# Twelve rounds of backward and forward list scheduling in the kernel's own instruction scheduler

**Profiler page.** How to read it: one execution, slowest core, us unless ns; L and a number is a source line. 1 busy time by engine, 2 the same in 40 slices (tenths; PEclk the granted TensorE clock), 3 DMA queues, 4 the chain that set the end, 5 groups by cost and what they waited for, 6 DMA issues and landing times.

```text
span 1072.4 us, 15024 instructions; the slowest of 8 cores (1064.4 to 1072.4 us)
## 1 busy us (share of the span) xinstructions
PE 992.0 (93%) x6092; PEld 466.8 (44%) x6206; DVE 499.8 (47%) x927; ACT 478.6 (45%) x640; POOL 205.9 (19%) x235
## 2 busy tenths in 40 slices
PE   1476978899999999999999999999999999999998
PEld 0233544454444444445444444444444444444443
DVE  2368786666655565644237842214421225312244
ACT  3458777687887888765226761110011110011100
POOL 1021333555434445411120000000000000000000
PEclk9568989999999999999999999999999999999999
DMA  9984367553444545920772033221042220022034
GB/s 231 296 233 118 73 115 110 99 89 51 69 60 70 83 66 81 166 51 1 235 207 49 1 60 68 40 40 20 1 89 40 40 40 1 1 40 40 1 142 172
DMA packets 24502, 90.80 MB, mean 85 GB/s; under 512 B 2672, under 2 KB 3568, under 8 KB 20976
## 3 DMA queue, kind: packets, MB, share of 16 engines
q0 software_dynamic: 16416, 53.71, 30.5%
q1 hardware_dynamic: 8016, 36.11, 9.5%
HBM read 135.14 MB, written 8.39 MB: 134 GB/s over the span
## 4 chain that ended last, share of the span: by engine, by line
PE 83%; DMA 7%; DVE 4%; ACT 3%; issue 1%; POOL 1%; SPq 0%; DVEq 0%; ACTq 0%; POOLq 0%
PE psall L1254 28%; PE psall L980 17%; PE psall L1268 14%; PE psall L1183 5%; DMA m1f<-mod 4%; PE psall L595 4%; PE psall L788 4%; PE psall L818 3%; PE psall L875 3%; DMA m2w<-mod 1%; ACT pT L791 1%; DMA wpl<-w_pl 1%; POOL qT L374 1%; PE psall L832 1%; PE psall L724 1%
## 5 line engine op out<-in xcount | busy, mean ns | idle before, releaser
L1254 PE MATMUL psall<-h2T,wu 128*128 128x512 bf16 x1379 | 303.2, 379 | 1.5
L1254 PEld LDWEIGHTS psall<-h2T,wu 128*128 128x128 bf16 x1408 | 137.7, 98 | 166.2 <-DMA wu<-w_up_p 0.3
L1257 ACT ACTIVATE sil<-psall 128x512 f32<-128x512 f32 x88 | 52.4, 596 | 338.1 <-PE psall L1254 338.1
L1258 DVE TENSOR_TENSOR actT<-psall,sil 128x512 bf16<-128x512 f32 x88 | 60.8, 691 | 234.4 <-PE psall L1254 228.5
L791 ACT ACTIVATE pT<-psall 128x1024 bf16<-128x1024 f32 x160 | 159.5, 1023 | 19.7 <-PE psall L788 19.3
L1268 PE MATMUL psall<-actT,wd 128*128 128x512 bf16 x690 | 151.7, 379 | 0.7
L1271 DVE SCALAR_TENSOR_TENSOR xacc<-psall,dotc,xacc 128x512 f32<-128x512 f32 x96 | 72.1, 751 | 80.0 <-PE psall L1268 78.5
L1268 PEld LDWEIGHTS psall<-actT,wd 128*128 128x128 bf16 x704 | 68.9, 98 | 83.1
L980 PE MATMUL psall<-hall,rg 128*128 128x512 bf16 x303 | 72.3, 380 | 1.6 <-issue 1.0
L370 POOL DMA_DIRECT2D wu<-w_up_p x22 | 11.7, 534 | 281.9 <-PE psall L1254 281.3
L796 DVE TENSOR_TENSOR pT<-pT,cmt 128x1024 bf16<-128x1024 bf16 x64 | 52.3, 817 | 25.1 <-ACT pT L791 24.7
(11 more groups left out here) (185 smaller groups left out, 1262.6 us busy)
## 6 DMA issues: line engine op xcount, KB each, us to landing
rg<-w_c POOLq DMA_DIRECT2D x60, 256.0 KB, 4.2
wu<-w_up_p POOLq DMA_DIRECT2D x22, 512.0 KB, 5.0
m1f<-mod SPq DMA_DIRECT2D x8, 1024.0 KB, 29.7
m2w<-mod POOLq DMA_DIRECT2D x16, 512.0 KB, 6.4
xacc<-xT SPq DMA_DIRECT2D x4, 2048.0 KB, 10.1
out<-xacc SPq DMA_DIRECT2D x32, 256.0 KB, 2.1
cw<-w_c POOLq DMA_DIRECT2D x6, 768.0 KB, 18.1
xsta<-xT SPq DMA_DIRECT2D x2, 2048.0 KB, 14.8
```

The lines of the kernel that those rows point to most:

```text
L1254: T.op("pe", lambda e, k=k, ab=ab: e.matmul(ps[bs + ab], lhsT=wu[us][:, ab, k, :], rhs=h2T[:, k, cc * 512:(cc + 1) * 512], start=(k == 0), ...
L1257: T.op("act", lambda e: e.activation(out=sil[si][:], in_=ps[bs], func=AF.Silu), reads=[PS(bs)], writes=[slk], tab="si")
L1258: T.op("dve", lambda e: e.tensor_tensor(out=actT[:, fi, cc * 512:(cc + 1) * 512], in0=ps[bs + 1], in1=sil[si][:], op=ALU.mult), reads=[PS( ...
```

**Old kernel.**

| what | value |
|---|---|
| median of 3 runs | 1074.23 us (1073.84 to 1075.21) |
| the profiled execution's own time | 1073.95 us |
| span of its slowest core, core 4 | 1072.4 us |
| spans of all cores | 1064.4 to 1072.4 us |
| PE busy | 992.0 us, 93% |
| VectorE, ScalarE, GpSimd busy | 499.8, 478.6, 205.9 us |
| chain that ended last | PE 83%, DMA 7%, VectorE 4%, ScalarE 3% |

**Task.**

```python
for l in range(DEPTH):                       # DEPTH = 1
    mod_x = silu(c) @ mod_w + mod_b          # six vectors per sequence
    hc = modulate(rms_norm(ctx), csh1, csc1) # 256 context tokens
    kc, vc = context keys (normed) and values
    h = modulate(rms_norm(x), sh1, sc1)
    proj = h @ w_in                          # q | k | v | pool channels | gates
    q, k = rope(rms_norm(q)), rope(rms_norm(k))
    attn = windowed attention, +-128 tokens, and all context keys, with a sink
    a = attn @ w_attn_proj
    p = multiscale_pool(pool channels) @ w_pool_proj
    x1 = x + g1 * ((sigmoid(ga) * a + sigmoid(gp) * p) @ w_out)
    h2 = modulate(rms_norm(x1), sh2, sc2)
    x = x1 + g2 * ((silu(h2 @ w_up_a) * (h2 @ w_up_b)) @ w_down)
```

**Change tried.** The greedy pass becomes a function, `forward`, that takes the priorities as an argument and returns the modelled end, the order, and each group's start, engine and cost. `backward` goes through the same graph from its end, on the engines and with the costs that the forward pass chose, in reversed order of start, and returns for each group its modelled distance from the end. `schedule` runs `forward` once on the old priorities, and then twelve times a `backward` and a `forward` whose priority is the distance from the end, longest first. In those rounds a group that needs another ScalarE function table is set back by 10 modelled us (`TABWAIT`) instead of 90 places (`TABPEN`). The order with the least modelled end is used. The operations, tiles, their addresses, buffers and what each depends on are not touched. The share factor for VectorE no longer multiplies the table cost, which only ScalarE has. The lines removed are cut here, as they stand in the function printed above.

```diff
@@ -27,6 +27,8 @@
 KB = 1024
 ABIAS = 20
 TABPEN = 90
+TABWAIT = 10
+PASSES = 12
 SHARE = 1.6
 
 
@@ -135,6 +137,120 @@
     def final_wait(self, eng, sems):
         self.finals.append((eng, sems))
 
+    def forward(self, preds, succ, pr, tabpen):
+        ng = len(self.groups)
+        left = [len(p) for p in preds]
+        rt = [0.0] * ng
+        start, used, took = [0.0] * ng, [None] * ng, [0.0] * ng
+        ready = {e: [] for e in self.ENG}
+        free = {e: 0.0 for e in self.ENG}
+        wire = 0.0
+        table = None
+        order = []
+        engs = self.engs
+
+        def swap(g, e):
+            x = self.groups[g][0].tab
+            return e == "act" and x is not None and x != table
+
+        def cost(g, e, t):
+            o = self.groups[g][0]
+            c = 1.28 if swap(g, e) else 0.0
+            own = o.alts[e][1] if o.alts else self.sums[g]
+            if e == "dve" and o.sb and free["pool"] > t + 0.3:
+                own *= SHARE
+            return c + own
+
+        def late(g, e):
+            x = self.groups[g][0].alts
+            return rt[g] + (x[e][2] if x and len(x[e]) > 2 else 0.0)
+
+        for g in range(ng):
+            if left[g] == 0:
+                for e in engs[g]:
+                    ready[e].append(g)
+        end = 0.0
+        for _ in range(ng):
+            best = None
+            for e in self.ENG:
+                if not ready[e]:
+                    continue
+                now = [g for g in ready[e] if late(g, e) <= free[e]]
+                if now:
+                    g = min(now, key=lambda x: pr[x] + (tabpen if swap(x, e) else 0))
+                    t = free[e]
+                else:
+                    g = min(ready[e], key=lambda x: (late(x, e), pr[x]))
+                    t = late(g, e)
+                c = cost(g, e, t)
+                key = (t, pr[g], c)
+                if best is None or key < best[0]:
+                    best = (key, e, g, t, c)
+            _k, e, g, t, c = best
+            for e2 in engs[g]:
+                ready[e2].remove(g)
+            free[e] = t + c
+            o = self.groups[g][0]
+            if e == "act" and o.tab is not None:
+                table = o.tab
+            start[g], used[g], took[g] = t, e, c
+            done = t + c + (0.22 if e == "pe" else 0.1)
+            near = t + c + (0.0 if e == "pe" else 0.06)
+            if o.dma is not None:
+                wire = max(wire, t + c) + o.nbytes / 290000.0
+                done = near = wire + 2.0
+            end = max(end, t + c)
+            order.append(g)
+            for h in succ[g]:
+                rt[h] = max(rt[h], near if engs[h] == (e,) else done)
+                left[h] -= 1
+                if left[h] == 0:
+                    for e2 in engs[h]:
+                        ready[e2].append(h)
+        return end, order, start, used, took
+
+    def backward(self, preds, succ, start, used, took):
+        ng = len(self.groups)
+        left = [len(x) for x in succ]
+        rt = [0.0] * ng
+        ready = {e: [] for e in self.ENG}
+        free = {e: 0.0 for e in self.ENG}
+        tail = [0.0] * ng
+        for g in range(ng):
+            if left[g] == 0:
+                ready[used[g]].append(g)
+        for _ in range(ng):
+            best = None
+            for e in self.ENG:
+                if not ready[e]:
+                    continue
+                now = [g for g in ready[e] if rt[g] <= free[e]]
+                if now:
+                    g = min(now, key=lambda x: -start[x])
+                    t = free[e]
+                else:
+                    g = min(ready[e], key=lambda x: (rt[x], -start[x]))
+                    t = rt[g]
+                if best is None or (t, -start[g]) < best[0]:
+                    best = ((t, -start[g]), e, g, t)
+            _k, e, g, t = best
+            ready[e].remove(g)
+            free[e] = t + took[g]
+            tail[g] = t + took[g]
+            for h in preds[g]:
+                o = self.groups[h][0]
+                if o.dma is not None:
+                    d = o.nbytes / 290000.0 + 2.0
+                elif used[h] == e:
+                    d = 0.0 if e == "pe" else 0.06
+                else:
+                    d = 0.22 if used[h] == "pe" else 0.1
+                rt[h] = max(rt[h], tail[g] + d)
+                left[h] -= 1
+                if left[h] == 0:
+                    ready[used[h]].append(h)
+        return tail
+
     def schedule(self):
         assert not self.open
         ng = len(self.groups)
@@ -148,82 +264,21 @@
                         preds[g].add(h)
             for h in preds[g]:
                 succ[h].append(g)
-        left = [len(p) for p in preds]
...
+        self.engs = [tuple(x[0].alts) if x[0].alts else (x[0].eng,) for x in self.groups]
+        self.sums = [0.0 if x[0].alts else sum(o.cost for o in x) for x in self.groups]
+        best = cur = self.forward(preds, succ, self.prio, TABPEN)
+        for _ in range(PASSES):
+            tail = self.backward(preds, succ, *cur[2:])
+            cur = self.forward(preds, succ, [-x for x in tail], TABWAIT)
+            if cur[0] < best[0]:
+                best = cur
         glob = []
-        for _ in range(ng):
...
+        for g in best[1]:
+            ops, e = self.groups[g], best[3][g]
             if ops[0].alts:
                 ops[0].eng, ops[0].fn = e, ops[0].alts[e][0]
-            done = t + c + (0.22 if e == "pe" else 0.1)
...
             self.order[e].extend(ops)
             glob.extend(ops)
-            for h in succ[g]:
...
         cnt = {e: 0 for e in self.ENG}
         dcnt = {}
         for e in self.ENG:
```

More of the change, by code:

```diff
@@ L150, in schedule @@
                 succ[h].append(g)
-        left = [len(p) for p in preds]
[L152 to L186, removed]
-        glob = []
-        for _ in range(ng):
[L189 to L210, removed]
+        self.engs = [tuple(x[0].alts) if x[0].alts else (x[0].eng,) for x in self.groups]
```

**Predicted.** The prediction took TensorE to bound the kernel, so only its idle time and slow clock could be won: 6 us of idle time plus about 1 us of clock, 1074.2 - 7 = 1067 us, between 1055 and 1077.

**Effect.** Change in run time: -0.77%.

| | before | after |
|---|---|---|
| median of 4 runs | 1074.68 us (1073.84 to 1075.21) | 1066.4 us (1065.94 to 1066.72) |
| ratio, 95% interval | | 0.9923 (0.9906 to 0.994) |
| the profiled execution's own time | 1073.95 us | 1066.35 us |
| spans of cores 0 to 7, us | 1066.4, 1069.9, 1064.4, 1069.4, 1072.4, 1065.6, 1070.9, 1065.3 | 1063.4, 1063.4, 1064.8, 1064.2, 1063.4, 1063.2, 1062.5, 1063.4 |
| mean of these spans | 1068.0 us | 1063.5 us |

The change makes the kernel 8.3 us faster. Between the two profiled executions the average core gains 4.5 us; the slowest one gains more, because the cores now end closer together.

The account below looks back on a forecast made before the run.

Parts of the forecast that it names:

- The first 55 us belong to the transfers: First 55 us: DMA share 0.96, TensorE idle 38.5 us, chain on modulation weights for 45.90 us; reordering leaves those megabytes there.
- A fifth of the 30.4 us of TensorE's idle time between 55 and 220 us would go: 55 to 220 us: a fifth of TensorE's 30.4 us idle time goes, 6 us.
- About 1 us from the clock: 55 to 220 us, clocks of 0.77 and 0.93: about 1 us won of 17.4 us bound to the clock.
- Nothing from the rest: Outside 55 to 220 us: no gain counted; order cannot help the last 852 us by more than a few us.
- The two late loads would be pulled forward: 55 to 220 us: priorities should pull forward second modulation and pooling weights, which hold the chain 10.78 and 10.23 us.
- The other side, queues held behind late inputs: 55 to 220 us: ready matmuls queue behind late inputs, idle 30.4 us grow a fifth, 1080 us; chance of slower 0.21.

Follow-up runs that it names:

- the first four experiments: Against the kernel before: old order to 80 us then new, 1067.1; new to 125 then old, 1073.0; old to 125 then new, 1072.7; old without 13 reloads, 1069.1 us.

**Why the prediction was right, and what it mis-sized.**

The prediction was 1067 us, from 1055 to 1077, and the kernel took 1066.4 us instead of 1074.7, a ratio of 0.9923 (0.9906 to 0.994).

The main cause: the new order from 80 us of the scheduler's modelled time on. With the old order up to 80 us and the new one behind it the kernel still took 1067.1 us (0.9931, 0.9914 to 0.9947). In the traces TensorE's idle time between 60 and 500 us fell by 4.1 us on the average core, from 27.5 to 23.3, while the mean of the core spans fell by 4.5 us. How the order does it is read from the rows and in part argued: the norms of the second and third token chunks share VectorE, ScalarE and GpSimd with the projections, and the new order begins the third chunk's norm 3.7 us earlier on the average core (134.1 instead of 137.8) and puts short operations that TensorE waits for between its multiplications. With the new order from 80 to 155 us alone the kernel took 1070.5 us in the one execution there is, about half of the gain.

- *The first 55 us belong to the transfers, and no order helps there.* Right: DMA was busy for 0.96 of them before and 0.95 after on the slowest core, and giving the start its old order back cost under 1 us (1067.1 against 1066.4 us). What it did not foresee is that the new start idles longer: 39.7 instead of 38.2 of the first 60 us on the average core.
- *A fifth of the 30.4 us of TensorE's idle time between 55 and 220 us would go, 6 us.* The place was right, the size too large: on the slowest core before and the slowest after, 30.4 us became 27.4 us, and TensorE's waits between 86 and 216 us fell by 2.4 us per core.
- *About 1 us from the clock.* On the average core it about cancels: the mean granted clock of the eight cores rose from 0.83 to 0.86 between 86 and 128 us (0.86 to 0.88 in all four kernels with the new order there, 0.83 in all four with the old one) and fell from 0.932 to 0.925 between 128 and 216. Between the two slowest cores it is mis-sized the other way: they are different cores, at 0.77 and 0.93 between 55 and 120 and between 120 and 220 us before and 0.80 and 0.95 after, and TensorE's busy time fell from 992.0 to 988.3 us for nearly the same number of recorded matmuls (6,092 and 6,090). So 3.7 of the 7.6 us between their spans are busy time, which fits the higher clock.
- *Nothing from the rest.* Wrong by 1.3 us: from 216 to 500 us the waits fell from 2.1 to 0.8 us per core.
- *Not in the sum at all*: the slowest core sets the time, and it stood 4.4 us above the mean of the cores before (1072.4 against 1068.0) and 1.3 us after (1064.8 against 1063.5). These 3.1 us and the average core's 4.5 make the 7.6 us between the two slowest spans; over all executions on record the same split is 2.5 and 5.3 us. The total came out near the forecast because this offset the gaps that were overestimated. That the size agrees within 1 us is therefore luck; the place and the direction are not.
- *The two late loads would be pulled forward.* Half right: the wait for the pooling weights went (0.7 us per core to none), that for the second modulation weights stayed (2.5 us before, 3.1 after). Leaving out 13 of the 16 loads of the latter in the old order made it 5.1 us faster (0.995, 0.9936 to 0.9965); by its waits the change did not collect this.
- *The other side, queues held behind late inputs, 1080 us.* It did not come about for the whole order, but a cut order shows the like: the new order up to 125 us with the old one behind gained 1.3 us (0.9988), though the first block of the second modulation weights, at about that point, started 3.3 us earlier. The last block, near 193 us, started only 0.5 us earlier: TensorE had waited the rest away.

The gain is not one wait. The largest that shrank was for a VectorE addition of 0.15 us that frees a PSUM bank, 3.9 us per core before and 1.1 after. With this one instruction moved forward in the old order its wait fell to 0.3 us, the next matmul's wait grew from 1.3 to 5.3 us, and the time stayed (0.9999, 0.999 to 1.0008). Nor is it the sum of an early and a late half: old up to 125 us and new behind gave 1.7 us (0.9984), its complement 1.3 us, the new order from 80 us on 7.4 us (0.9931). Nor did the new penalty for ScalarE's function tables save any loads of them: the slowest core loads 41 tables before and 42 after.

Open: why the cores of a pair end closer together after the change. With the old order up to 80 us and the new one behind, the kernel has the same mean of the cores as the change (1063.2 us each, over all executions) but still 3.7 us between the cores of a pair, so the new start has a share in it; which transfer of the start does it was not tried. Leaving out the 13 loads in the old order narrowed the pairs too, from 5.7 to 3.3 us, so those loads have a part in it as well. For the stretch from 80 to 155 us alone there is no interval, and no run gives the part that the new order behind 155 us has. The new order also moves some work to another engine, as a rotary table from VectorE to GpSimd, and every mixed order took the engine choices along with the order; no run separates the two.

**What to carry to other kernels.**

When several engines feed TensorE from in-order queues, the instruction named by its longest wait may only be the last of a row of things that stand too late: ask what the next instruction waits for before moving one. Here the new order paid only where a coupled stretch was reordered as a whole, and the two orders cut through its middle kept 1.3 and 1.7 us of it. Judge such a change on all cores, because the time is the slowest core's, and the average core can gain much less (4.5 of the 8.3 us between the two profiled executions).

**What the runs showed of the hardware.**

Cores 0 and 1, 2 and 3, 4 and 5, 6 and 7 end as pairs, one of them late, in the kernel before. Over its 18 executions beside the first four experiments the later core of a pair ended at 1071.4 us and the earlier at 1065.7 on average, 5.7 us apart, and which of the two was late changed from run to run. After the change it was 1063.9 and 1062.6, 1.2 us apart, over four executions; in the old order without the 13 reloads 3.3 us. In the profile of the kernel before, TensorE of the later core of each pair (1, 3, 4, 6) waited 2.9 to 4.4 us for the second modulation weights, and that of the earlier one 1.2 to 1.6 us. Behind that wait the granted clock was low, for longer on three of the later cores (core 1 is the exception). Core 4, where it averaged 0.52 from 184 to 191 us, and core 0, where it averaged 0.57 from 182 to 186 us and was 1.00 behind:

```profile
184.00 0.59 PE L1039 MATMUL psall<-csil,m2w 128*128 128x2 bf16 x16 [3.43 <-DMA m2w<-mod]
187.22 3.59 PE L595 MATMUL psall<-hall,wq 128*128 128x512 bf16 x8
```

```profile
180.29 0.55 PE L1039 MATMUL psall<-csil,m2w 128*128 128x2 bf16 x16 [1.39 <-DMA m2w<-mod]
187.68 1.90 PE L595 MATMUL psall<-hall,wq 128*128 128x512 bf16 x8
```

Eight matmuls of the same form took 3.59 us at the low level (0.50) and 1.90 us at the full one. So a late load cost the core its wait and then slow matmuls behind it.

That the two cores of a pair share HBM bandwidth is what the Trainium skill says ("HBM Reference", Specifications (TRN2)); the pairs and the waits for loads fit that, but no run here measured the shared bandwidth itself.
